# Sixteen experts in sixteen steps of 64 home rows and 64 rows beside them, in place of nineteen tiles of 96 and 32 rows

**Trace summary.** How to read it: one execution, slowest core, us unless ns; L and a number is a source line. 1 busy time by engine, 2 the same in 40 slices (tenths; PEclk the granted TensorE clock), 3 DMA queues, 4 the chain that set the end, 5 groups by cost and what they waited for, 6 DMA issues and landing times. The chain is left out here.

```text
span 2915.5 us, 46764 instructions
## 1 busy us (share of the span) xinstructions
PE 2382.3 (82%) x19830; PEld 1498.3 (51%) x19830; DVE 820.0 (28%) x1920; ACT 503.0 (17%) x1254; POOL 523.5 (18%) x753
## 2 busy tenths in 40 slices
PE   7699999999999926656578749998999477999970
PEld 2388888888888814434354535544445322333320
DVE  1321112112111103232322457771343301111108
ACT  1000000000000002323311446660000000111111
POOL 1001101110110232323110015450000111222330
PEclk9789999999999958868788879999999598999985
DMA  9947876876787563544298444448464599888234
GB/s 350 318 158 286 305 293 237 290 284 249 281 288 284 178 217 131 202 190 182 82 342 303 131 127 148 143 152 262 170 224 165 211 413 380 319 322 299 86 112 145
DMA packets 188326, 674.77 MB, mean 231 GB/s; under 512 B 37269, under 2 KB 55541, under 8 KB 158864
## 3 DMA queue, kind: packets, MB, share of 16 engines
q1 hardware_dynamic: 135016, 427.84, 41.3%
q0 software_dynamic: 50080, 233.95, 21.2%
q10 hardware_dynamic: 3024, 9.96, 0.9%
HBM read 784.59 MB, written 161.63 MB: 325 GB/s over the span
## 5 line engine op out<-in xcount | busy, mean ns | idle before, releaser
L3197 PE MATMUL bank<-ring,hsT 128*32 128x512 f32 x1536 | 233.3, 609 | 35.7 <-DMA xt<-in_w_gate_up,gidx 35.6
L2405 PE MATMUL bank<-ring,xt 128*128 128x512 f32 x512 | 228.3, 607 | 7.1 <-DMA ring<-in_w_o 7.1
L3197 PE MATMUL bank<-xt,hsT 128*32 128x512 f32 x512 | 232.9, 609 | 0.0
L548 PE MATMUL bank<-even_pages,xt 128*128 128x256 f32 x960 | 215.2, 382 | 0.0
L548 PE MATMUL bank<-ring,xt 128*128 128x256 f32 x960 | 214.3, 381 | 0.5 <-ACT proj_stage L613 0.5
L548 PE MATMUL bank<-even_pages 128*128 128x256 f32 x960 | 211.4, 381 | 0.0
L548 PEld LDWEIGHTS bank<-even_pages,xt 128*128 128x128 f32 x960 | 180.0, 190 | 48.4 <-issue 12.6
L548 PEld LDWEIGHTS bank<-ring,xt 128*128 128x128 f32 x960 | 181.5, 190 | 37.2 <-issue 13.1
L548 PEld LDWEIGHTS bank<-even_pages 128*128 128x128 f32 x960 | 181.1, 190 | 36.9 <-issue 12.9
L2405 PEld LDWEIGHTS bank<-ring,xt 128*128 128x128 f32 x512 | 98.8, 195 | 129.6 <-issue 129.5
L3197 PEld LDWEIGHTS bank<-ring,hsT 128*32 128x32 f32 x1536 | 64.5, 112 | 186.2 <-issue 184.4
(11 more groups left out here) (546 smaller groups left out, 3479.1 us busy)
## 6 DMA issues: line engine op xcount, KB each, us to landing
ring<-in_w_gate_up SPq DMA_DIRECT2D x32, 2048.0 KB, 8.8
ring<-in_w_in SPq DMA_DIRECT2D x60, 1024.0 KB, 14.4
out<-in_cache_dil POOLq DMA_DIRECT2D x28, 2044.0 KB, 11.9
ring<-in_w_ada SPq DMA_DIRECT2D x43, 1024.0 KB, 8.8
ring<-in_w_ada SPq DMA_DIRECT2D x16, 2048.0 KB, 21.2
ring<-in_w_o SPq DMA_DIRECT2D x16, 2048.0 KB, 15.8
wd<-in_w_down SPq DMA_DIRECT2D x16, 2048.0 KB
proj_stage<-in_w_ada SPq DMA_DIRECT2D x21, 1024.0 KB, 7.3
```

What stands on the lines that cost most here:

```text
L548: last = pe.matmul(bank[q][i][:, 0:HB], a[:, k, q, :], b[:, k, :], start=(start and k == 0), stop=(k == 7), skip_group_check=True)
L2405: mm = pe.matmul(u_bank[u % 5][:, :], R.xt[:, k, t * P:(t + 1) * P], R.ring[:, sl + k // 8, k % 8, :], start=(k == 0), stop=(k == KT - 1))
L3197: last = pe.matmul(bank[GR * c:GR * c + GR, :], lhs[:, GR * c:GR * c + GR], home if c < 3 else granule, start=start, stop=stop)
```

**Old kernel.**

| | us |
|---|---|
| median of 3 runs | 2853.34 |
| the runs | 2852.36 to 2863.24 |
| span of the profiled execution | 2915.5 |
| experts and last norm in that span, from about | 2300 to its end |

**Task.**

```
N_EXPERTS = 16      TOP_K_EXPERT = 2      D_EXPERT = D_MODEL // 8     # 256
def hier_moe(h, w_rg, b_rg, w_re, b_re, w_gu, w_dn):
...
    top_v, top_i = lax.top_k(le_sel, TOP_K_EXPERT)
    w = pg_sel * jax.nn.softmax(top_v, -1)
    eid = gsel[:, None] * EXPERTS_PER_GROUP + top_i
    gates = jnp.einsum('nke,nk->ne', jax.nn.one_hot(eid, N_EXPERTS, dtype=jnp.float32), w)
    gu = jnp.einsum('nd,edf->nef', hf, w_gu)
    hid = jax.nn.silu(gu[..., :D_EXPERT]) * gu[..., D_EXPERT:] * gates[..., None].astype(gu.dtype)
    y = jnp.einsum('nef,efd->nd', hid, w_dn)
```

**Patch.** There are sixteen tiles and no others. Rows 64 to 127 of tile j are the first 64 home rows of expert j, with static weights. Rows 0 to 63 are the rows "beside": the next rows of expert j where it has more than 64; where it has not, a block of 64 rows of an expert with more than 128, if one is left over, else nothing. For each tile the router writes a number 0, 1 or 2 into `slot_of`: 0 and 1 are the two ring pairs (own weights), 2 is the third place, which POOL fills (foreign weights). Ring and `xt` have become one tensor `weights`, and `wd` and `gwd` one `wd` of three places, so that one register value reaches each. PE loads the register once for each tile; `either` adds it to the address of the moving operand. Every k step is now one static matmul of 64 columns, one register operation and one matmul of 64 columns with the register's address. The far tiles and their semaphores, the clearing of `gwd` and the loads of foreign weights for far tiles are gone. `load_last` waits once, for down(15). The router's index arithmetic has other and fewer steps, and one small table (`own_slot`) more is loaded.

```
@@ class R
-        self.ring = self.sb("ring", [P, 4, 8, BLK])
-        self.xt = self.sb("xt", [P, KT, TOK])
+        self.weights = self.sb("weights", [P, 4 * 8 * BLK + KT * TOK])
@@ load_last: the loads of x0, x1 and lng stand above this, g, x2, x3, lnb, avg and sixteen small ones below
-    eng.wait_ge(far_used, 2 * NFAR)
@@ phase_router, the index chain
-            dve.scalar_tensor_tensor(pg_[:, :], pt[:, :], -1.0, pq[:, :], ALU.add, ALU.add)
...
-            dve.tensor_tensor(pr[:, :], px[:, :], pr[:, :], ALU.add)
-            dve.drain()
+            dve.scalar_tensor_tensor(pf_[:, :], pt[:, :], -2.0, pq[:, :], ALU.add, ALU.add)
+            dve.tensor_scalar(pa[:, :], pq[:, :], 2.0, None, ALU.is_ge)
+            dve.tensor_scalar(ph[:, :], pq[:, :], 0.0, float(HALF), ALU.is_equal, ALU.mult)
...
+            dve.tensor_tensor(W["slot"][:, :], spare[:, :], own_slot[:, :], ALU.add)
@@ phase_experts, gpsimd
-            eng.memset(gwd[:, :, :], 0.0).then_inc(s["hs_zero"], 1)
...
-            for x in range(NFAR):
-                far(3 * x + 2)
...
+            for j in range(NE):
+                if j + 2 < NE:
+                    gather(j + 2)
                 if j + 1 < NE:
-                    near(j + 1)
-                else:
-                    far(0)
-                    far(1)
+                    foreign(j + 1)
                 scatter(j)
@@ phase_experts, tensor
+            def either(stacked, slot, size, at):
+
+                return stacked[:, at:at + 2 * size + BLK][:, bass.ds(slot * size, BLK)]
+
+            def gate_up(j, half, slot):
...
+                pe.wait_ge(R.ring_full[2 * (j % 2) + half], 16 * (first + j // 2) + 16)
+                pe.wait_ge(s[f"gg_in{half}"], 16 * j + 16)
+                for k in range(8 * half, 8 * half + 8):
+                    pe.matmul(gu_bank[HALF:P, :], hsT[j % 2][:, k, HALF:P], R.ring[:, 2 * (j % 2) + half, k % 8, :], start=(k == 0), stop=(k == KT - 1))
+                    last = pe.matmul(gu_bank[0:HALF, :], hsT[j % 2][:, k, 0:HALF], either(R.weights, slot, GU, k * BLK), start=(k == 0), stop=(k == KT - 1))
+                last.then_inc(R.ring_used, 1)
...
+                    for f in range(2):
+                        at = f * D + c * BLK
+                        pe.matmul(d_bank[c][HALF:P, :], hidT[j % 2][:, f, HALF:P], wd[:, (j % 2) * DN + at:(j % 2) * DN + at + BLK], start=(f == 0), stop=(f == 1))
+                        last = pe.matmul(d_bank[c][0:HALF, :], hidT[j % 2][:, f, 0:HALF], either(wd, slot, DN, at), start=(f == 0), stop=(f == 1))
+                    last.then_inc(s["dn"], 1)
...
+            for j in range(NE):
+                slot = pe.value_load(slot_of[0:1, j:j + 1], min_val=0, max_val=2)
+                gate_up(j, 0, slot)
```

More of the change, by code:

```diff
@@ L2846, in phase_router @@
         lg = R.sb("lg", [P, NTT, 20], ctx=ctx)
-        br, first, before, real, pair_no, steps = (W[n] for n in ("br", "first", "before", "real", "pair_no", "steps"))
+        br, first, before, real, pair_no, steps, own_slot = (W[n] for n in ("br", "first", "before", "real", "pair_no", "steps", "own_slot"))
         ones = R.sb("ones_sb", [P, P], ctx=ctx)
@@ L2855, in phase_router @@
         pre = R.sb("rt_pre", [P, NTT + 1, 16], ctx=ctx)
[L2856 to L2861, removed]
+        more = R.sb("rt_more", [P, 2, 16], ctx=ctx)
+        cum = R.sb("rt_cum", [P, 2, 2, 16], ctx=ctx)
+        ahead = R.sb("rt_ahead", [P, 2, 16], ctx=ctx)
+        late = R.sb("rt_late", [P, NE, 16], ctx=ctx)
+        over_e = R.sb("rt_over_e", [P, 16, NTHR - 1], ctx=ctx)
+        over_p = R.sb("rt_over_p", [P, NP, NTHR], ctx=ctx)
+        passed = R.sb("rt_passed", [P, NP, NE], ctx=ctx)
+        whose, taken, spare = (R.sb(f"rt_w{i}", [P, NE], ctx=ctx) for i in range(3))
         pid = R.sb("rt_pid", [P, 1], ctx=ctx)
-        pg_, pa, px, pw = (R.sb(f"rt_g{i}", [P, NP], ctx=ctx) for i in range(4))
+        pf_, pa, ph = (R.sb(f"rt_g{i}", [P, NP], ctx=ctx) for i in range(3))
         prod = R.sb("rt_prod", [P, 2, NTT, 16], ctx=ctx)
@@ L2885, in _ @@
             for n in range(NP):
-                last = pe.matmul(R.banks[7][:, 0:NGT], at_row[:, n, :], at_tile[:, n, :], start=(n == 0), stop=(n == NP - 1))
+                last = pe.matmul(R.banks[7][:, 0:NE], at_row[:, n, :], at_tile[:, n, :], start=(n == 0), stop=(n == NP - 1))
             last.then_inc(s["table"], 1)
@@ L3192, in rows_T @@
                 last.then_inc(s["hsT_ps"], 1)
-            def four(bank, lhs, home, granule, start, stop):
-                for c in range(4):
-                    last = pe.matmul(bank[GR * c:GR * c + GR, :], lhs[:, GR * c:GR * c + GR], home if c < 3 else granule, start=start, stop=stop)
-                return last
-            def gate_up(j, half):
+            def either(stacked, slot, size, at):
+                return stacked[:, at:at + 2 * size + BLK][:, bass.ds(slot * size, BLK)]
+            def gate_up(j, half, slot):
                 if half == 0:
@@ L3227, in hid_T, with down @@
                 last.then_inc(s["hidT_ps"], 1)
[L3229 removed]
+            def down(j, slot):
                 pe.wait_ge(s["hidT_done"], j + 1)
[L3231 to L3249 removed]
@@ L3262, in _ @@
                 hid_T(j)
-                down(j)
+                down(j, slot)
         @block.scalar
         def _(act):
-            for j in range(NGT):
-                gated(act, j)
+            for j in range(NE):
+                act.wait_ge(R.ring_used, gu_done(j))
                 if j >= 2:
                     act.wait_ge(s["hid"], j - 1)
-                act.activation(sg[j % 2][:, :], gu_bank[:, 0:DE], ACT.Silu).then_inc(s["silu"], 1)
+                act.activation(sg[j % 2], gu_bank[:, 0:DE], ACT.Silu).then_inc(s["silu"], 1)
                 act.wait_ge(s["hidT_ps"], j + 1)
@@ L3291, in _ @@
                 evac(0, g)
-            for j in range(NGT):
-                if j + 1 < NGT:
+            for j in range(NE):
+                if j + 1 < NE:
                     evac(j + 1, 0)
```

240 lines of the change are left out of this document (87 added, 153 removed).

**Forecast.** PE was taken to bound the steady near tiles, transfers the stretch from 2388 to 2457. Terms summed to -103.9 us on the profiled 2915.5; less 62.2 us over the median, with the saving scaled, 2751.6, stated as 2750, range 2725 to 2800.

**Effect.** New time over old: 0.9683, so faster.

The changed kernel takes 2770.45 us, median of 4 runs (2762.38 to 2772.56); the kernel before 2852.85 (2850.85 to 2863.24). The ratio is 0.9683, 95% interval 0.9659 to 0.9707. The forecast was 2750 with a range of 2725 to 2800. So the direction and the two largest terms held in kind, and the forecast gain was too large: 103.9 us, where the medians give 82.4 and the two profiles 89.3. Behind the difference stand several wrong terms, not one.

A forecast was written before the change was run, and what follows sets the result against it.

The forecast's parts named there:

- Far tiles, -76.9: End of the expert phase: the time from the end of down of tile 15 to that of tile 18 goes, -76.9 us.
- -2.2 for tile 16's transposes: Tile 15: it no longer transposes tile 16's rows, 2 x 1.10 us saved.
- The last norm's loads, +8: After the last matmul: all 24 loads now wait for down(15), delaying the norm by 8 us, lower bound 0.
- Granule loads, -40.1: Tile 0's first matmul to down of tile 4: waits for granule weights go, with slow clock, -40.1 us; one foreign load remains.
- Start, -6.9: Ahead of tile 0's first matmul: clearing 3.51, tile 0's granule wait 2.0 and router steps 1.4 us go.
- The term for POOL's clearing: Start of the expert phase: POOL no longer clears gwd ahead of the gathers, 3.51 us saved.
- Skew, +14.2: Expert matmuls: each of 33 unbroken blocks ends one pass of 0.43 us later, +14.2 us; 0 if passes can be interleaved.
- Register instructions and the register's load, 0: PE: 384 register instructions, bounds 0 and 207 us, and 16 register loads, 0 to +16 us; both taken as hidden, 0.
- Rival C: Expert k steps: the register instruction makes the column groups run one behind the other, +336 us, about 3072; chance 0.05.
- E: Tile starts on PE: the register's load is exposed, up to +16 us, 2765; chance 0.13.
- Rival B: Expert k steps: weight loads don't hide behind the other group's matmul, 105 us more, 2855, no change; chance 0.08.
- Rival D: Early tiles: the granule stall does not go or was smaller in unprofiled executions, 2790 without the 40.1 us; chance 0.12.

The follow-up runs named there:

- before_near_only: The kernel before without its three far tiles, which are empty with these inputs, and without the wait for them in the norm's loads: 2805.78 us, ratio 0.9802.
- before_granules_empty: The kernel before with no granule's weights loaded, so rows beyond 96 of four experts get wrong weights: 2821.16 us, ratio 0.9852.
- clear_again: The changed kernel with POOL's clearing of the third place of wd put back ahead of the clearing of the two hs: 2772.5 us in one run.
- rows_first: The changed kernel with SP's loads of w_down for tiles 0 and 1 waiting for the gathers of those tiles' rows: 2767.52 us, ratio 0.9669.
- fixed_weights: The changed kernel with fixed weight addresses, no register load or register instructions; 22 rows of expert 8 get wrong weights: 2770.89 us, ratio 0.9671.

**Why the prediction was right, and where its sizes failed.**

**Far tiles, -76.9: right.** They were PE's work and nothing else, and the stretch is gone. The step beside it, -2.2 for tile 16's transposes, gave 1.3: the last period is 2652.74 - 2629.93 = 22.81 against 24.08. Those transposes had covered part of silu and the product, and without them PE waits for both (0.9 us on `hid`); before_near_only shows the same (22.74 against 23.98).

**The last norm's loads, +8: mis-sized, it measured +16.7.** The sum took 16.4 us of issue and, separately, 20 us of transfer. It treated the 15.1 us of issue of before as a fixed cost, though one of those 21 had taken 3.00 us. With all 24 behind the last matmul more of them are slow (single ones of 1.44, 2.09, 6.09 us), so that the pairs go out 24.1 us behind the last matmul and still find transfers ahead (9.36 us, against 7.12). The two effects add, 14.4 + 2.2; the forecast took a value between them. What slows an issue is not shown; it was seen only where many loads had been issued in a row.

**Granule loads, -40.1: mis-sized, it measured -25.0.** The cause was right (before_granules_empty: -39.9 in that stretch), but the step "12.6 MB once, 30 us, for which tiles 0 and 1 give some 40" failed. It counted bytes and when PE needs them, and left out what stands behind them in POOL's queue: tile 0's scatter, the rows of tile 3, and tile 2's empty load, for which PE waits as for any other. That is 10.6 + 1.2 us of waiting and, behind the wait, a half at a lower clock (2322.09 to 2330.99, 8.9 us in place of 7.05, granted clock 0.80). Tile 0's first half took 9.55 us in place of the 8.77 of before. These four and 0.4 of slower periods are 14.9 of the 15.1.

**Start, -6.9: mis-sized, -3.6 with the router.** The term for POOL's clearing was worth 0.2, as clear_again shows. The wait that took its place is the one for 4.2 MB of w_down, issued by SP at the phase's start: the rows land at 15.1 us with the clearing and at 14.9 without. The forecast never asked what else was moving at that time. Tile 0's wait for its granule went as said, about 2 us, and the router gave 1.0 of 1.4. The slow first half of tile 0, which the forecast left in because PE would be just as idle, was there (9.55 us), and it was not bound to stay: rows_first shows 7.11.

**Skew, +14.2: wrong, it measured about +1.5** (16 tiles of 0.09)**.** The step assumed that both passes of the home matmul come ahead of both of the other. PE's timeline of the changed kernel, at the start of a half:

```profile
2356.10 0.64 PE L3163 MATMUL bank<-weights,hsT 128*64 128x512 f32 x1
2356.10 0.64 PE L3164 MATMUL bank<-weights,hsT 128*64 x1
2356.58 0.59 PE L3163 MATMUL bank<-weights,hsT 128*64 128x512 f32 x1
2356.58 0.59 PE L3164 MATMUL bank<-weights,hsT 128*64 x1
2357.01 0.59 PE L3163 MATMUL bank<-weights,hsT 128*64 128x512 f32 x1
2357.01 0.59 PE L3164 MATMUL bank<-weights,hsT 128*64 x1
```

The records of the two groups alternate pass by pass, with the register instruction between them. Their starts lie 0 to 0.24 us apart, about half a pass of 0.43 us at most; a half is 7.0 us as before, which the forecast had named as the sign of no skew, and its "0 if they can still be interleaved" was the case. The error worked against the others: start, granules, transposes and tail fell short of the forecast by 3.3 + 15.1 + 0.9 + 8.7 = 28 us, and the skew that did not come gave 13 of them back. That was luck: with the skew at 0 the same sum gives -118.1, a time near 2735, 35 us below the measured one.

**Register instructions and the register's load, 0: right** (fixed_weights). The load of the register is in the trace: 16 records of TENSOR_LOAD at L3191, median 0.302 us, half of the 600 ns that the forecast quotes, each with 0.151 us of register operations behind it; a register instruction at L3164 takes 0.046 us. Rival C is out, and so is E. **Rival B is out too:** the weight loads of either group run while matmuls of both are in flight, with 64 columns as with 32:

```profile
2356.15 0.14 PEld L3163 LDWEIGHTS bank<-weights,hsT 128*64 128x64 f32 x1
2356.16 0.14 PEld L3164 LDWEIGHTS bank<-weights,hsT 128*64 128x64 f32 x1
```

Both stand within the matmuls that began at 2356.10 and last to 2356.74. (Ends of matmuls are modelled in the profile; that a half keeps its 7.0 us says the same.) The page "TensorE: Matmul & The Clock Gate" of the Trainium skill, Part 3, "What overlaps and what doesn't", allows this only for another row group; all of these use 128 rows, so here the trace disagrees. Strict first in, first out by the same part is not contradicted, counted by whole matmuls; it did not decide how their passes lie.

**Rival D** (the stall stays) had two fifths of the truth: 16.8 of its 41.8 us stayed, for another tile and another reason.

**What to carry to other kernels.**

Work that does nothing can still cover something else, and so can a wait. Before counting a removed clearing, tile or transpose as gain, look for what else was in flight in that stretch (here: w_down loads, the norm's loads, silu) and move that too; the three moves took the phase from 527.5 to 490.8 us. A DMA that moves nothing can still land late behind others of its queue; give bulk loads that may or may not come a time at which nothing that PE needs stands behind them. A register that picks the address of a matmul's moving operand cost 0.09 us a tile here.

**What the runs showed of the hardware that was not expected.**

- The issue of a small DMA on SP mostly took 0.42 to 0.6 us, and up to 6.09 us where some 7.7 MB of loads had been issued in the 10 us ahead of it (2669.59 in the changed kernel; 6.04 one load later in before_near_only).
- An indirect load whose indices all lie outside the table landed 28.2 us after its issue, behind a scatter, a gather and loads of 6.3 MB issued on the same queue in the 24 us before, while home loads of 2 MB on SP's queue took 13.5 us.
- Two column groups of 64, one with a fixed and one with a register's address, keep beside each other over a whole half without a pass of delay (0.1 us apart in the half that ends at 2292.9, 0.23 in the next, 0.01 at most in the one that starts at 2356.10).
- The load of a register from a tensor on PE took 0.302 us (median of 16), and it did not show in the time.
